# A two-layer hybrid decoder step on 8 cores: sample products inside the weight loops, and reordered waits

**Trace summary.** One profiled execution on the slowest core, in us unless ns is written; L12 is line 12 of the kernel. 1 busy time (PEld: TensorE's weight loads), 2 busy tenths in 40 slices (PEclk: granted clock), 3 DMA queues, 4 the chain that ended last, 5 costly groups with the idle time before them and its releaser, 6 DMA issues.

```text
span 3275.9 us, 44289 instructions; the slowest of 8 cores (3265.9 to 3275.9 us)
## 1 busy us (share of the span) xinstructions
PE 2810.4 (86%) x17052; PEld 1334.5 (41%) x17052; DVE 1528.3 (47%) x1747; ACT 1026.0 (31%) x1650; POOL 701.4 (21%) x772
## 2 busy tenths in 40 slices
PE   1869988799989998797997798969999799977976
PEld 0434444344444444343443344434444344433432
DVE  1544334466245344477245333436745444446732
ACT  1232113344233214344114111334434322344421
POOL 1230001044011000256122100013411110004631
PEclk9989999899999998899998899979999899988988
DMA  6435452367777632344673444315857774333331
GB/s 158 115 59 116 87 87 49 52 114 132 177 164 133 119 71 52 66 68 84 147 175 54 105 84 85 71 30 102 146 124 161 133 157 78 58 79 52 62 76 55
DMA packets 97246, 321.98 MB, mean 98 GB/s; under 512 B 12624, under 2 KB 15184, under 8 KB 96016
## 3 DMA queue, kind: packets, MB, share of 16 engines
q0 software_dynamic: 62064, 225.73, 40.7%
q1 hardware_dynamic: 34976, 93.41, 9.2%
HBM read 497.07 MB, written 30.49 MB: 161 GB/s over the span
## 4 chain that ended last, share of the span: by engine, by line
PE 68%; DVE 11%; POOL 8%; issue 5%; ACT 4%; DMA 2%; SPq 1%; POOLq 0%; DVEq 0%; ACTq 0%
PE PS L330 43%; PE PS L751 9%; PE PS L335 9%; DVE WU L1178 3%; PE PS L600 3%; POOL STS L1591 2%; ACT WU L1011 2%; POOL MR L1658 2%; PE PS L353 2%; POOL KVU L1673 1%; DMA RX<-wsS 1%; DVE NMX L1438 1%; POOL KVU L1676 1%; DVE WU L1175 1%; DVE MR L1178 1%
## 5 line engine op out<-in xcount | busy, mean ns | idle before, releaser
L330 PE MATMUL PS<-HB,RING 128*128 128x512 bf16 x6464 | 1490.9, 388 | 138.4 <-DVE SB L1404 38.2
L330 PEld LDWEIGHTS PS<-HB,RING 128*128 128x128 bf16 x6464 | 627.5, 100 | 896.8 <-issue 215.4
L1557 POOL DMA_DIRECT2D RING<-wall x364 | 199.4, 551 | 1967.4 <-PE PS L335 1056.0
L1175 DVE SCALAR_TENSOR_TENSOR WU<-PS,PP,WU 128x1023 f32<-128x1023 f32 x352 | 450.8, 1281 | 172.9 <-ACT HF L1067 154.0
L1178 DVE TENSOR_TENSOR WU<-PS,WU 128x1024 f32<-128x1024 f32 (+1 forms) x144 | 176.2, 1224 | 482.6 <-PE PS L335 254.9
L751 PE MATMUL PS<-MR,RING 128*128 128x512 bf16 x1408 | 320.8, 383 | 0.0
L1178 DVE TENSOR_TENSOR RX<-RX,PS 128x512 f32<-128x512 f32 (+1 forms) x160 | 120.8, 791 | 420.6 <-PE PS L758 166.0
L974 ACT ACTIVATE WU<-PS 128x1024 f32<-128x1024 f32 x128 | 131.1, 1024 | 562.5 <-PE PS L330 562.4
L1062 ACT ACTIVATE WU<-PS,PP 128x1024 f32<-128x1024 f32 x176 | 211.3, 1204 | 302.0 <-PE PS L330 140.0
L330 PE MATMUL PS<-MR,RING 128*128 128x512 bf16 x1024 | 241.9, 379 | 0.0
L1658 POOL TENSOR_TENSOR MR<-WU 128x1024 bf16<-128x1024 f32 x88 | 208.8, 2374 | 2.8 <-DVE WU L1175 1.5
(11 more groups left out here) (212 smaller groups left out, 2439.8 us busy)
## 6 DMA issues: line engine op xcount, KB each, us to landing
RING<-wall POOLq DMA_DIRECT2D x364, 512.0 KB, 6.7
RX<-WU SPq DMA_DIRECT2D x128, 131.5 KB, 9.2
RING<-ckT POOLq DMA_DIRECT2D x32, 512.0 KB, 7.9
RING<-cvN POOLq DMA_DIRECT2D x32, 512.0 KB, 7.9
WU<-xpT SPq DMA_DIRECT2D x16, 512.0 KB, 17.0
RX<-xpT SPq DMA_DIRECT2D x16, 512.0 KB, 11.5
xmid<-RX SPq DMA_DIRECT2D x16, 512.0 KB, 6.1
WU<-xmid SPq DMA_DIRECT2D x16, 512.0 KB, 12.1
```

What stands on the lines that cost most here:

```text
L330: ins = pe.matmul(ps[:, h, :], lhs(kc), rhs(kc)[:, hs(h)], start=(kc == 0), stop=(kc == nk - 1))
L1175: return dve.scalar_tensor_tensor(out=out, in0=in0, scalar=scalar, in1=in1, op0=op0, op1=op1)
L1557: pool.dma_start(out=RING[s][:, :], in_=src).then_inc(*E.up(f"w{s}", name, by=16))
```

**Starting point.**

| what | before |
|---|---|
| median of three runs | 3278.89 us (3278.05 to 3415.8) |
| profiled execution, its time and its span | 3277.42 us, 3275.9 us |
| TensorE matmul busy | 2810.4 us (86%), 17052 instructions |
| VectorE, ScalarE, GpSimd busy | 1528.3 us (47%), 1026.0 us (31%), 701.4 us (21%) |
| mean granted TensorE clock, slowest core | 0.939 |
| last column of the token block squared at launch | 38.5 us after the start |
| first product of the first instance | 79.56 us after the start |
| last wide product to the end of the span | 3239.9 to 3275.9 us |
| GpSimd's root for the sample in that tail | 10.6 us |
| sixteen wide products after the long gaps, and elsewhere | 5.2 to 6.3 us, 3.6 us |
| wait before a short-conv product at 244.59 us | 13.23 us |
| granted clock from 560 to 640 us (attention) | 0.80 |
| granted clock from 1040 to 1280 us (merge to attention) | 1.00 |

**Reference program.**

```python
def decoder_layer(x, mem_k, mem_v, buf_a, buf_b, buf_d, buf_f, past, lw):
    h = rmsnorm(x, g_mix)
    z = h @ w_in
    a_val, a_gate, gb, gc, hb, uv, xd, gate_pre = jnp.split(z, points, axis=-1)
    a, new_a = causal_dwconv(a_val * jax.nn.sigmoid(a_gate), buf_a, conv_a_w, conv_a_b)   # width 31
    y_a = jax.nn.silu(layernorm(a, ln_a_g, ln_a_b)) @ w_a_out
    cb, new_b = causal_dwconv(gc * hb, buf_b, conv_b_w, conv_b_b)                         # width 3
    y_b = (gb * cb) @ w_b_out
    u, v = jnp.split(jax.nn.gelu(uv), 2, axis=-1)
    v = layernorm(v, ln_c_g, ln_c_b)
    y_c = chunk_spatial_gate(u, v, w_s, b_s) @ w_c_out
    pd, new_d = causal_multiscale_pool(xd, buf_d, past)                                   # windows 2, 4, 8, 16
    y_d = (per_group(pd, w_d_grp) * scale_d) @ w_d_out
    g_a, g_b, g_c, g_d = jnp.split(jax.nn.sigmoid(gate_pre), N_BRANCH, axis=-1)
    x = x + (g_a * y_a + g_b * y_b + g_c * y_c + g_d * y_d) @ w_mix_out
    q = (rmsnorm(x, g_xattn) @ w_q).reshape(n, t, X_HEADS, X_HEAD_DIM)
    p = jax.nn.softmax(jnp.einsum('nthd,nmhd->nhtm', q, mem_k) * (X_HEAD_DIM ** -0.5), axis=-1)
    x = x + jnp.einsum('nhtm,nmhd->nthd', p, mem_v).reshape(n, t, D_MODEL) @ w_xo
    up, new_f = causal_dwconv(rmsnorm(x, g_ffn) @ w_up, buf_f, ffn_conv_w, ffn_conv_b)    # width 3
    fa, fb = jnp.split(up, 2, axis=-1)
    return x + (jax.nn.silu(fa) * fb) @ w_down, new_a, new_b, new_d, new_f, v
```

**Patch.**

- Launch: only two ring units are loaded ahead of the token block; the others wait for its sixth column. The row sums of the chunk mixer's matrices move from launch behind the mixers' convolution. The sample's norm runs first.
- The reciprocal root of the sample's norms moves from GpSimd (add, power) to ScalarE (Ln, Exp).
- The sample's 64-column products, separate groups of eight until now, are issued step by step after the two wide ones with the same weights.
- Mixers: other buffers (VW, SQC) for v and the squares; a VectorE copy takes over one ScalarE copy; the sample's pool chain, its group products and its branch-a scaling are ordered later.
- Attention: the scores start earlier and mix with the query and output products; ScalarE instead of VectorE empties the turned weights.
- FFN: the sample's first two up units and first two down columns are done later, separately, and hold their weights till then; the sample's GpSimd work has two buffers and ScalarE meets it later.
- Tail and last instance's entry: squares of whole columns, both halves' norms at once, whole-column output stores.

```diff
-            def both(ps, lhs, rhs, nk):
+            def both(ps, lhs, rhs, nk, sample=None, cols=None):
                 for kc in range(nk):
                     for h in range(2):
                         ins = pe.matmul(ps[:, h, :], lhs(kc), rhs(kc)[:, hs(h)], start=(kc == 0), stop=(kc == nk - 1))
+                    if sample is not None:
+                        ins = pe.matmul(sample, lhs(kc), cols(kc), start=(kc == 0), stop=(kc == nk - 1))
                 return ins
...
-            w.wait_ge(*E.at("dve_pro", "ws"))
-            for l in range(NL):
-                ps = fixed(6 + l, ("rs", l), ("dve_pro", "bias", l))
-                pe.matmul(ps, ONE, WST[:, l, :, :], start=True, stop=True).then_inc(*E.up("pe_pro", "rs", l))
...
+            w.wait_ge(*E.at("dve_pro", "zero"))
+            ones_sample("pe_n0", "act_n0", 0, 1)
             ones_half("pe_n0", "act_n0", "act_n0", 0, 1, 0)
             ones_half("pe_n0", "act_n0", "act_n0", 0, 1, 1)
-            ones_sample("pe_n0", "act_n0", "dve_n0", 0, 1)
...
                 for o in range(8):
-                    if p == 0:
-                        fixed(6, (q, "gS", o), (V, "maS", o))
                     for k in range(4):
                         gw = wt("g", o, k // 2)
-                        both(pair((q, "g", o, k), (A, "g", o, k)), lambda kc: tile(gw, (k % 2) * 8 + kc), hb, 8).then_inc(*E.up(P, "g", o, k))
-                        if p == 0:
-                            group(PS[:, 6, k * 64:(k + 1) * 64], lambda kc: tile(gw, (k % 2) * 8 + kc), lambda kc: HS[:, kc, :], 8)
+                        if p == 0 and k == 0:
+                            fixed(6, (q, "gS", o), (V, "gyS", o))
+                        both(pair((q, "g", o, k), (A, "g", o, k)), lambda kc: tile(gw, (k % 2) * 8 + kc), hb, 8, PS[:, 6, k * 64:(k + 1) * 64] if p == 0 else None, hsm).then_inc(*E.up(P, "g", o, k))
...
+                w.wait_ge(*E.at(V, "h", 2, 1, 7))
+                for j in range(8):
+                    proj1("q", 1, j, HB, (A, "q", 1, j))
+                    if j in (0, 2, 4, 6):
+                        scores(j // 2)
+                    if j in (5, 7):
+                        turn((j - 5) // 2)
+                turn(2)
+                scores(4)
+                turn(3)
+                if p == 0:
+                    w.wait_ge(*E.at(V, "hS", 2))
+                    sample8("q", hsm, "qS", (A, "qS"))
...
                 for o in range(8):
                     ps = pair((q, "dn", o), (V, "dn", o))
+                    ride = p == 1 and o > 1
+                    if p == 1 and o == 2:
+                        sample_dn(0)
+                        sample_dn(1)
                     for kc in range(22):
...
-                        if p == 1:
-                            if o == 0 and kc == 0:
-                                w.wait_ge(*E.at(G, "finS", 21))
-                                fixed(6, (q, "dnS"), (V, "dnS"))
-                            ins = pe.matmul(PS[:, 6, o * 64:(o + 1) * 64], tile(ws, t % 16), FINS[:, kc, :], start=(kc == 0), stop=(kc == 21))
...
+            def factor_sample(P, A, k):
+                w.wait_ge(*E.at(P, "nS", k))
+                act.activation(STS[:, 0, :], PS[:, 6, 0:64], AF.Ln, bias=EPS).then_inc(*E.up(A, "lnS", k))
+                w.wait_ge(*E.at(A, "lnS", k))
+                act.activation(STS[:, 0, :], STS[:, 0, :], AF.Exp, scale=-0.5).then_inc(*E.up(A, "rS", k))
...
+                def turned(t):
+                    w.wait_ge(*E.at(P, "pt", t))
+                    act.copy(PT[:, :, t * 128:(t + 1) * 128], PSb[:, place[(q, "pt", t)], :].rearrange("p (c n) -> p c n", c=8)).then_inc(*E.up(A, "pt", t))
...
-            def norm_sample(P, V, G, k, gain):
-                w.wait_ge(*E.at(P, "nS", k))
-                dve.tensor_copy(STS[:, 0, :], PS[:, 7, 0:64]).then_inc(*E.up(V, "rS", k))
-                w.wait_ge(*E.at(G, "rS", k))
+            def norm_sample(A, V, k, gain):
+                w.wait_ge(*E.at(A, "rS", k))
...
-                taps(0)
-                for c in range(1, 4):
-                    cu(c)
-                    taps(c)
...
-            for n in loads[:SLOTS]:
+
+            for n in loads[:2]:
                 load(n)
-            issued[0] = SLOTS
+            issued[0] = 2
...
+            w.wait_ge(*E.at("d_zc5", 0))
+            while issued[0] < SLOTS:
+                load(loads[issued[0]])
+                issued[0] += 1
...
-                    if i == 1 and p == 0:
-                        w.wait_ge(*E.at(V, "l3S"))
-                        rsqrt(STS[:, 1, :], 64, G, "l4S").then_inc(*E.up(G, "l4S"))
+                if p == 0:
+                    w.wait_ge(*E.at(V, "l3S"))
+                    rsqrt(STS[:, 1, :], 64, G, "l4S").then_inc(*E.up(G, "l4S"))
```

More of the change, by code:

```diff
@@ L438, in tensor_program @@
                         vs(c)
-                    if q == 3 and c < 2:
-                        ones_half(P, ("act2", "act3")[c], A, q, 5, c)
+                    if q == 3 and c == 0:
+                        ones_half(P, "act2", A, q, 5, 0)
+                    if q == 3 and c == 1:
+                        ps = fixed(7, (q, "n", 5, 1), (A, "ln", 5, 1))
+                        for kc in range(8):
+                            w.wait_ge(*E.at("act2", "sq", 5, 1, kc))
+                            ins = pe.matmul(ps, ONES[:, 0, :], Wb(2, 4096)[:, kc * 512:(kc + 1) * 512], start=(kc == 0), stop=(kc == 7))
+                        ins.then_inc(*E.up(P, "n", 5, 1))
                 if p == 0:
@@ L498, in tensor_program @@
                     free("cv", c // 2)
+                if q == 0:
+                    w.wait_ge(*E.at("dve_pro", "ws"))
+                    for l_ in range(NL):
+                        ps = single(("rs", l_), ("dve_pro", "bias", l_))
+                        pe.matmul(ps, ONE, WST[:, l_, :, :], start=True, stop=True).then_inc(*E.up("pe_pro", "rs", l_))
+                    ps = single(("rsS",), ("dve_pro", "biasS"))
+                    for l_ in range(NL):
+                        ins = pe.matmul(ps[:, l_ * 256:(l_ + 1) * 256], ONE[0:64, :], WSS[:, l_, :, :], start=True, stop=True)
+                    ins.then_inc(*E.up("pe_pro", "rsS"))
                 for c in range(4):
                     ws = wt("u", c // 2)
-                    both(pair((q, "u", c), (A, "u", c)), lambda kc: tile(ws, (c % 2) * 8 + kc), hb, 8).then_inc(*E.up(P, "u", c))
+                    if p == 0 and c == 0:
+                        fixed(6, (q, "uS"), (V, "sbS"))
+                    both(pair((q, "u", c), (A, "u", c)), lambda kc: tile(ws, (c % 2) * 8 + kc), hb, 8, PS[:, 6, c * 64:(c + 1) * 64] if p == 0 else None, hsm).then_inc(*E.up(P, "u", c))
                     ps = pair((q, "sp", c), (V, "sb", c))
@@ L518, in tensor_program @@
                         vs(6 + c // 2)
+                if p == 0:
+                    ps = fixed(7, (q, "dgS"), (A, "ydS"))
+                    w.wait_ge(*E.at(V, "pdS"))
+                    for c in range(4):
+                        ins = pe.matmul(ps[:, c * 64:(c + 1) * 64], WDG[:, l, c, :], SB1[:, c * 64:(c + 1) * 64], start=True, stop=True)
+                    ins.then_inc(*E.up(P, "dgS"))
                 pm = pair((q, "pm"), (V, "lsub", 3))
                 for c in range(4):
-                    w.wait_ge(*E.at(A, "cvb", c))
+                    w.wait_ge(*E.at(V, "cvc", c))
                 both(pm, lambda kc: ONES[:, 1, :], lambda kc: Y[1][:, kc, :], 4).then_inc(*E.up(P, "pm"))
@@ L526, in tensor_program @@
                 SQw = SQt[:, :].rearrange("p (c n) -> p c n", c=4)
+                for c in range(4):
+                    w.wait_ge(*E.at(A, "cvb", c))
                 both(pq, lambda kc: ONES[:, 1, :], lambda kc: SQw[:, kc, :], 4).then_inc(*E.up(P, "pq"))
@@ L575, in tensor_program @@
+                    if p == 0 and o == 0:
+                        for k in range(4):
+                            sample_y(o, k)
                     free("y", o)
@@ L663, in tensor_program @@
                         ones_half(P, A, A, q, 2, 1)
[L664 to L681, removed]
-                values(0)
-                proj8("x", 0, MB, lambda kc: (A, "o", 0, kc))
-                for t in range(4, 8):
-                    turn(t)
+                        if p == 0:
+                            ones_sample(P, A, q, 2)
+                w.wait_ge(*E.at(V, "h", 2, 1, 7))
[8 more added lines that the diff above has]
+                turn(3)
+                if p == 0:
+                    w.wait_ge(*E.at(V, "hS", 2))
+                    sample8("q", hsm, "qS", (A, "qS"))
+                for u in range(4):
+                    free("q", u)
+                values(0)
+                scores(5)
+                w.wait_ge(*E.at(A, "o", 0, 7))
+                for o in range(8):
+                    proj1("x", 0, o, MB, (V, "x", 0, o))
+                    if o in (1, 3):
+                        scores(6 + o // 2)
+                    if o in (2, 4, 5, 7):
```

(121 more changed lines are left out.)

312 lines of the change are left out of this document (154 added, 158 removed).

**Predicted.** TensorE was taken to bound the kernel, so the change is worth the idle time it removes. The terms summed to 215 us: 3279 - 215 = 3064, rounded up to 3070 us, range 2985 to 3160.

**Effect.** Faster: a run takes 4.4% less time than it did.

The changed kernel takes 3135.2 us (median; before 3279.04). The ratio is 0.9562, 95% interval 0.9540 to 0.9584, so it is 4.4% or 144 us faster. In some executions the cores of one die show a lower granted clock and take longer; the times compared are those of the others. The profiled execution took 3135.15 us, with a span of 3133.5 us.

What follows compares the result with a forecast made beforehand.

Steps and rivals of the forecast that it cites:

- the sample's up products: FFN up projection: TensorE's 24.4 us wait before these products was expected to go nearly whole.
- short waits of the up projection: Up projection: TensorE's 2.6 us waits were expected to shrink only in part, giving 10 us.
- Riding itself pays nothing: Sample's 64-column products: a narrow one costs 29 ns apart and 28 ns riding, so riding alone gains nothing.
- The wait of the sample's first down products for GpSimd: Before the down projection: 38.9 us of TensorE waiting was expected to go nearly whole.
- The 26 us before the last short-conv product: Mixers' short conv: about 26 of the 36.3 us wait before its last product was expected to go.
- The 25.3 us in attention: Attention: the 25.3 us wait for weights held behind the sample's norm was expected to go nearly whole.
- the short waits: Attention: TensorE's short waits were expected to shrink only in part, giving 25 us.
- Launch: Kernel start: TensorE's real work was to start near 50 us instead of 79.6, giving 30 us.
- The tail: Kernel end: losing GpSimd's root was to give 10.6 us and the joined halves 5.
- The clock: After long gaps sixteen wide products take 5.2 to 6.3 instead of 3.6 us; seven gaps were to give back 15.
- The merge's short waits: Merge: TensorE's 2.7 us waits were expected to shrink only in part, giving 5 us.
- The way to the slower side: ScalarE's copies and held weight slots become the limit, adding 25 us in four instances: about 3330 us; slower, chance 0.02.

**Why the prediction was right, and where its sum was too large.**

3070 us was forecast, with 2985 to 3160 as the range; 3135.2 us was measured. The direction and the range held. The sum promised 215 us and 144 came, so 71 are missing.

The prediction's main step was that TensorE bounds this kernel and that the change is worth the waits it takes out. That is the main cause of the gain: TensorE's waits fell from 441 to 327 us, which is 115 of the 142 us by which the profiled spans differ. Most of it went at launch, in the stretch from layer norm to attention, and before the down projections. Undone one at a time, the smaller ring start cost 16 us, the new attention order 37 us and the deferred down products 27 us. Those three were run. The share of the sample's root, moved from GpSimd to ScalarE, was not run alone. In attention two waits of 12.6 us stayed away when only the order was put back, and in the tail the root is gone from the trace.

The step that failed is the sample's up products. The prediction counted their 24.4 us wait as gone, and took another 10 us from short waits of the up projection: 34 us. The up projection of the two instances that carry the sample grew by 43 us instead, 77 us away from that, which is more than the whole miss of 71. Riding means that each narrow product of the sample follows the two wide ones with the same weights. So the sample's single PSUM bank is now claimed ahead of the wide products, at the head of every group of four units, when ScalarE has not yet emptied it. That gave ten waits of 5.48 us, 54.8 us in sum, and half clock for the first products after each (0.92 granted in that stage, 0.95 before). Given a second bank, with the ride kept, the kernel took 3056.8 us, 78 us less. I had priced the ride by its columns and had not asked where its bank is claimed, though the diff showed the claim ahead of the wide products.

The same move cost a little at a second place, which no run took back. In the short conv the sample's other bank is claimed ahead of the wide products of the third projection, and two waits of 5.7 us stand where there had been 3.2 us in sum.

Point by point:

- "Riding itself pays nothing" held. With the narrow products behind the loops and all waits kept, the kernel took 3136.5 us, and a narrow product cost 29 ns in either place. The Trainium skill, page "TensorE: Matmul & The Clock Gate", section "Wait — 56ns, not 53.3ns?", gives start-to-start at the higher clock as the columns over 2.4 GHz plus about 2.5 ns; by that 64 columns are an estimated 29.2 ns and 512 are 215.8. The trace agrees with 29 and 216 ns, whether or not the same weights were used just before.
- The wait of the sample's first down products for GpSimd (38.9 us) was counted as gone. It did go, but putting those products back at the first column cost only 27 us. In the second instance 9.4 us had come back as waits for the next block's squares, which wait for that block's load. The load starts when GpSimd's last sample product is done, and it also landed later than with the products put back (median 17.1 instead of 11.0 us from issue), which by itself is enough for these 9.4 us (an estimate: with the faster landing the squares would have been ready before TensorE came). That the weight slots held for the deferred products caused this, by being reloaded together, fits the trace and was not tested.
- The 26 us before the last short-conv product were counted as gone and did not go at all. They moved to the merge's first product, as 16.6 and 16.2 us in two instances, because VectorE prepares the variance of the sample's branch a after all taps and GpSimd's root of 10.59 us still follows. With the variance prepared ahead of the taps, the kernel took 3114.5 us, 20.7 less.
- The 25.3 us in attention, for weights held behind the sample's norm, went with the root on ScalarE: in the old order of attention, but with that root, no wait over 4.0 us stood there. The order was mis-sized: 25 us were expected of the short waits, and undoing it cost 37.
- Launch was forecast at 30 us and gave 31.5. With all eight ring slots loaded first again, the first product came 17.9 us later; the other 13.6 belong to the row sums' move and the rest of the launch, which no run parted.
- The tail was forecast at 15.6 us and gave 9.4. The root left it, but eight VectorE operations over whole columns (9.67 us) can now start only when the whole factor is there.
- The clock was to give back 15 us, over seven gaps. Its mean went from 0.939 to 0.960, and the spans differ by 27 us more than the waits do: an estimated 27 us, so this term was too small, even with the half clock that came in the up projection.
- The up projection's short waits for VectorE were to give 10 us. They were 32.1 us in 12 waits before, a line that is not among the waits cited for them, and 27.2 us in 12 waits after: 5 us.
- The merge's short waits were to give 5 us and gave 12 (38.2 to 26.1).
- The way to the slower side (ScalarE's copies and held slots as a new limit, 25 us in each instance) did not happen: ScalarE's busy time rose by 16 us in all, and no wait of TensorE for a weight slot shows in the down projections. Held slots may stand behind the 9.4 us above, at most.

**What to carry to other kernels.**

Here a small side product cost the time of its columns in either place, so price a move of it by its buffer: at which point of the main stream is the buffer claimed, and has the slow reader emptied it by then? One more buffer was worth 78 us here, more than half of what the whole rework gained. A wait that leaves one place often stands in the next one, so follow the chain behind it (here a 10.6 us root, and a load that waits for the same product) until its end meets something that has slack.

**What the runs showed of the hardware.**

GpSimd's power operation took 10.59 us for 64 columns on 128 partitions; ScalarE's Ln and Exp of the same tile took 0.22 and 0.24 us.

A two-column VectorE operation lasted as long as the GpSimd multiply beside it. With two banks, VectorE and then GpSimd:

```profile
1289.74 2.71 DVE L1257 TENSOR_TENSOR WU<-WU,SGM 128x2 f32<-128x2 f32 x1
```
```profile
1290.06 2.36 POOL L1755 TENSOR_TENSOR MR<-WU 128x1024 bf16<-128x1024 f32 x1
```

The two end at 1292.45 and 1292.42 us. The same operation takes 0.16 us elsewhere. The mean of its 42 instances in that stage was 509 ns in the changed kernel and 934 ns with two banks, 17.8 us more in sum, which is where VectorE's busy time rose from 134.5 to 151.3 us. Of the 42, 8 lasted over 0.4 us in the changed kernel and 20 with two banks, and each of these 28 overlaps a GpSimd operation; so, with TensorE's waits gone, VectorE met GpSimd more often. The Trainium skill, page "SBUF — State Buffer", section "SBUF: two separate sides", says that VectorE and GpSimd share a pair of ports, and that when a VectorE instruction with two SBUF inputs meets a GpSimd instruction that reads SBUF, the one that starts first holds the pair for its whole instruction while the other blocks. The common end of these two rows agrees with the blocking. Which of them held the pair the rows leave open, as VectorE's row starts 0.32 us before GpSimd's.
